# Pairing two heads per block in the matrix-memory stage of a two-model transformer kernel

**Profile.** How to read it: one execution, slowest core, us unless ns; L and a number is a source line. 1 busy time by engine, 2 the same in 40 slices (tenths; PEclk the granted TensorE clock), 3 DMA queues, 4 the chain that set the end, 5 groups by cost and what they waited for, 6 DMA issues and landing times.

```text
span 2169.1 us, 31266 instructions
## 1 busy us (share of the span) xinstructions
PE 2111.2 (97%) x12437; PEld 1793.9 (83%) x12437; DVE 1595.6 (74%) x2456; ACT 905.9 (42%) x1401; POOL 468.4 (22%) x395
## 2 busy tenths in 40 slices
PE   6999999999999999999999999999999999999998
PEld 3887778888888878899999877778888888859998
DVE  6786666799778986777988776778976675687465
ACT  3313332342333342445444546654223333365454
POOL 0001220322301010213351263233222011214301
PEclk9999999999999999999999999999999999999999
DMA  9442224446675653345766452222765552515552
GB/s 321 164 146 89 77 78 155 156 155 233 235 251 193 213 176 122 117 147 195 235 232 199 131 157 68 68 97 94 246 222 189 193 182 71 116 40 153 178 188 85
DMA packets 250248, 345.35 MB, mean 159 GB/s; under 512 B 31168, under 2 KB 181608, under 8 KB 249336
## 3 DMA queue, kind: packets, MB, share of 16 engines
q1 hardware_dynamic: 248864, 339.11, 48.3%
q10 hardware_dynamic: 1240, 4.24, 0.6%
HBM read 342.23 MB, written 1.10 MB: 158 GB/s over the span
## 4 chain that ended last, share of the span: by engine, by line
PE 87%; DVE 6%; ACT 3%; issue 2%; POOL 1%; DMA 1%; SPq 0%; DVEq 0%; POOLq 0%; ACTq 0%
PE PS L818 25%; PE PS L820 25%; PE PS L819 25%; DVE w_l L1935 2%; PE PS L1282 1%; PE PS L1099 1%; PE PS L1122 1%; PE PS L1108 1%; DVE a_l L2122 1%; DVE work L2112 1%; PE PS L1308 1%; PE PS L873 1%; PE PS L1400 1%; ACT w_h L1481 1%; PE PS L868 1%
## 5 line engine op out<-in xcount | busy, mean ns | idle before, releaser
L818 PE MATMUL PS<-a_h,w_h 128*128 128x512 f32 (+1 forms) x2560 | 878.2, 343 | 9.1 <-DVE a_l L2067 4.9
L820 PE MATMUL PS<-a_h,w_l 128*128 128x512 f32 (+1 forms) x2560 | 871.3, 340 | 0.0
L819 PE MATMUL PS<-a_l,w_h 128*128 128x512 f32 (+1 forms) x2560 | 871.2, 340 | 0.0
L1935 DVE TENSOR_TENSOR w_l<-ring,w_h 128x1024 fp32r<-128x1024 f32 (+1 forms) x406 | 519.8, 1321 | 257.3 <-ACT w_h L1481 256.5
L1481 ACT ACTIVATE w_h<-ring 128x1024 fp32r<-128x1024 f32 (+1 forms) x408 | 401.0, 1033 | 449.2 <-PE PS L820 446.2
L818 PEld LDWEIGHTS PS<-a_h,w_h 128*128 128x128 f32 x2560 | 486.1, 190 | 88.5 <-issue 32.9
L820 PEld LDWEIGHTS PS<-a_h,w_l 128*128 128x128 f32 x2560 | 486.1, 190 | 54.3
L819 PEld LDWEIGHTS PS<-a_l,w_h 128*128 128x128 f32 x2560 | 486.2, 190 | 52.4
L2709 POOL TENSOR_TENSOR hid<-hid 128x256 f32<-128x256 f32 (+1 forms) x128 | 144.0, 1129 | 384.3 <-ACT hid L1463 307.2
L1463 ACT ACTIVATE hid<-PS 128x512 f32<-128x512 f32 (+1 forms) x124 | 61.7, 501 | 300.7 <-PE PS L820 300.7
L1998 DVE CUSTOM_DVE_ANT_0 ring<-ring,work 128x1024 f32<-128x1024 f32 x132 | 172.5, 1325 | 0.7 <-DVE mod L1998 0.7
(11 more groups left out here) (248 smaller groups left out, 2870.8 us busy)
## 6 DMA issues: line engine op xcount, KB each, us to landing
ring<-in_w_ff SPq DMA_DIRECT2D x64, 1024.0 KB, 5.5
ring<-in_ffn_w SPq DMA_DIRECT2D x64, 1024.0 KB, 5.4
ring<-in_ada_w_2T SPq DMA_DIRECT2D x44, 1024.0 KB, 5.0
ring<-in_w_in SPq DMA_DIRECT2D x42, 1024.0 KB, 5.4
ring<-in_w_modT SPq DMA_DIRECT2D x28, 1024.0 KB, 5.0
ring<-in_w_mod SPq DMA_DIRECT2D x20, 1024.0 KB, 5.2
ring<-in_mlstm_w_in SPq DMA_DIRECT2D x12, 1024.0 KB, 5.7
ring<-in_w_o SPq DMA_DIRECT2D x8, 1024.0 KB, 5.3
```

The lines of the kernel that those rows point to most:

```text
L818: nc.tensor.matmul(out, stat[0], mov[0], start=start, stop=False, **kw)
L819: nc.tensor.matmul(out, stat[0], mov[1], start=False, stop=False, **kw)
L820: return nc.tensor.matmul(out, stat[1], mov[0], start=False, stop=stop, **kw)
L1935: V.tensor_tensor(w_l[:, n % 2, c], ring[:, slot_of[split_raw[n]], c], w_h[:, n % 2, c].bitcast(F32), ALU.subtract).then_inc(s_wl, 1)
```

**Starting point.**

| what | value |
|---|---|
| time, median of 3 runs | 2171.17 us (2171.03 to 2171.18) |
| span of the profiled execution, first to last instruction | 2169.1 us |
| granted TensorE clock, mean over the span | 0.995 |
| TensorE matmul (PE) busy | 2111.2 us, 97% |
| VectorE (DVE) busy | 1595.6 us, 74% |
| ScalarE (ACT) busy | 905.9 us, 42% |
| GpSimd (POOL) busy | 468.4 us, 22% |
| share of PE in the chain that ended last | 87% |
| matrix-memory stage: first scores, last transposes start | 1283.8 us, 1435.3 us |

**Task.**

```python
def _mlstm_mixer(u_ctx, u_lat, w_in, gate_b, head_norm, w_out, need_ctx):
    def project(u):
        q, k, v, o, gates = jnp.split(u @ w_in, splits, axis=-1)
        q = q.astype(F32).reshape(bsz, n, A_HEADS, A_DQK)                      # 8 heads of 64
        k = k.astype(F32).reshape(bsz, n, A_HEADS, A_DQK) * (A_DQK ** -0.5)
        v = v.astype(F32).reshape(bsz, n, A_HEADS, A_DV)                       # 8 heads of 128
        ...
    hcf, st_f = _mlstm_direction(cq, ck, cv, cf[0], cf[1], zero, need_ctx)     # context, then latents
    hlf, _ = _mlstm_direction(lq, lk, lv, lf[0], lf[1], st_f, True)
    ...
    def finish(hf, hb, o):
        hs = hf + flip(hb)
        hn = hs * lax.rsqrt(jnp.mean(hs * hs, axis=-1, keepdims=True) + NORM_EPS)
        hn = hn * head_norm.astype(F32).reshape(A_HEADS, A_DV)
        return (hn.reshape(bsz_, n, vd).astype(o.dtype) * jax.nn.sigmoid(o)) @ w_out
```

**Modification.** Blocks are reordered so that neighbours are two heads with the same query rows. Their two score products go one right behind the other, the even head on array rows 0 to 63 and the odd head on rows 64 to 127, into the same two banks as before. The next pair's scores stand behind the transposes of the first block of a pair. VectorE weighs both blocks, makes the denominators of both together, and joins both; ScalarE scales both together. Four heads' decay rows are loaded ahead, where two were, and two heads end at a time, the last two included. The first product after the stage takes both their mean squares in.

```diff
-        decay_rows = (work[:, 5, :].rearrange("p (d n) -> p d n", d=2), bias[:, :, :])
+        decay_rows = (work[:, 5, :].rearrange("p (d n) -> p d n", d=2), bias[:, :, :],
+                      hid[:, 12:14, :], hid[:, 14:16, :],
+                      work[:, 5, :].rearrange("p (d n) -> p d n", d=2), bias[:, :, :],
+                      big[:, 0:5:4, :], big[:, 1:6:4, :])
...
@@ -645,6 +648,18 @@
         def hidden_free(ph, g):
 
             return release[ph["steps"][max(g - 2, 0)]["s"] - (1 if g < 3 else 0)]
+
+        def block_of(b):
+
+            return 2 * (b // 8) + b % 2, b % 8 // 2
+
+        def ended(b, since):
+
+            return block_of(b - since)[0] if b >= since and (b - since) % 8 >= 6 else None
+
+        def sums_before(hh, ctx_pair):
+
+            return 4 * (hh // 2) + 2 * ctx_pair + hh % 2
 
         def mbuf(b):
...
                         if ph["src"] == "m" and i == 0:
-                            for ks in (range(0, 3), range(3, 8)):
+                            for ks in (range(0, 2), range(2, 4), range(4, 8)):
                                 if ks[0]:
-                                    mean_square(MH - 1)
+                                    mean_square(MH - 3 + ks[0] // 2)
                                 for k in ks:
                                     if k == KC // 2:
...
 
-                    def qk(b):
-                        hh, qt = b // 4, b % 4
-                        if b >= 2:
-                            pe.wait_ge(s_W, b - 1)
-                        c0 = 0 if qt < 2 else LAT
-                        base = HD * (hh % 2)
-                        nc.tensor.matmul(PS[:, 3 + b % 2, 0:ALL - c0],
-                                         mq[base:base + HD, hh // 2, P * qt:P * qt + P],
-                                         mk[base:base + HD, hh // 2, c0:ALL], start=True, stop=True).then_inc(s_qk, 1)
+                    def pair_qk(j):
+
+                        (hh, qt), c0 = block_of(2 * j), 0 if j % 4 < 2 else LAT
+                        if j:
+                            pe.wait_ge(s_W, 2 * j)
+                        for a in range(2):
+                            rows = slice(HD * a, HD * a + HD)
+                            mm = nc.tensor.matmul(PS[:, 3 + a, 0:ALL - c0], mq[rows, hh // 2, P * qt:P * qt + P],
+                                                  mk[rows, hh // 2, c0:ALL], start=True, stop=True)
+                        mm.then_inc(s_qk, 1)
 
                     def turn(b):
-                        nk = 4 if b % 4 < 2 else 2
+                        nk = 4 if block_of(b)[1] < 2 else 2
                         pe.wait_ge(s_P, b + 1)
                         if b >= 1:
...
 
-                    def values(pr):
-
-                        hh, ctx_pair = pr // 2, pr % 2
+                    def values(b):
+
+                        hh, qt = block_of(b)
+                        ctx_pair = qt // 2
                         k0 = 2 if ctx_pair else 0
-                        pe.wait_ge(s_mpt, 2 * pr + 2)
+                        pe.wait_ge(s_mpt, b + 1)
                         if not ctx_pair:
                             if hh >= 2:
...
                                 mm.then_inc(s_unit, 1)
 
                     n = 4 * MH
-                    qk(0)
-                    qk(1)
+                    pair_qk(0)
                     for b in range(n):
-                        if b + 2 < n:
-                            qk(b + 2)
+                        if b % 2 and b + 1 < n:
+                            pair_qk(b // 2 + 1)
                         dense(b)
                         turn(b)
-                        if b % 2 == 0 and b:
-                            values(b // 2 - 1)
-                        if b % 4 == 2 and b > 4:
-                            mean_square(b // 4 - 1)
-                    values(2 * MH - 1)
+                        if b and block_of(b - 1)[1] % 2:
+                            values(b - 1)
+                        if ended(b, 3) is not None:
+                            mean_square(ended(b, 3))
+                    values(n - 1)
                 elif kind == "s_in":
                     steps, chans = ph["steps"], dict(stays=True, n=LAT)
...
-                            load_rows(1)
+                            for hh in range(4):
+                                load_rows(hh)
                         if i == 0:
                             act.wait_ge(s_unit, u + 1)
...
+                        if b % 2 == 0:
+                            scale(b)
+                            scale(b + 1)
                         if b + 2 < n:
                             decay(b + 2)
-                        if qt == 2 and hh + 2 < MH:
-                            act.wait_ge(s_D, 4 * hh + 4)
-                            load_rows(hh + 2)
-                        if qt == 1 and hh >= 1:
-                            head_out(hh - 1)
-                        if qt == 1 and hh >= 2:
-                            norm_and_gate(hh - 2)
+                        if b == 8:
+                            act.wait_ge(s_D, 8)
+                            act.wait_ge(s_qk, 4)
+                            for hh in (4, 5, 6):
+                                load_rows(hh)
+                        if b == 16:
+                            act.wait_ge(s_qk, 8)
+                            load_rows(7)
+                        if ended(b, 2) is not None:
+                            head_out(ended(b, 2))
+                        if ended(b, 6) is not None:
+                            norm_and_gate(ended(b, 6))
                         for i in range(2):
                             t = tile_to_prepare(b, 1 + i)
                             if t is not None:
                                 round_half(ph["s"] + t, i)
-                        if qt == 3 and hh >= 1:
-                            log_variance(hh - 1)
-                        if qt == 3 and hh >= 2:
-                            round_out(hh - 2)
+                        if ended(b, 4) is not None:
+                            log_variance(ended(b, 4))
+                        if ended(b, 8) is not None:
+                            round_out(ended(b, 8))
                         if piece(b) is not None and piece(b)[0] % 2 == 0 and piece(b)[1] % 2:
                             output_gate(piece(b)[0], piece(b)[1] // 2)
                         turned(b)
-                    norm_and_gate(MH - 2)
-                    head_out(MH - 1)
-                    round_out(MH - 2)
-                    log_variance(MH - 1)
-                    norm_and_gate(MH - 1)
-                    round_out(MH - 1)
+                    for last in (head_out, log_variance, norm_and_gate, round_out):
+                        last(MH - 2)
+                        last(MH - 1)
                 elif kind == "s_in":
                     for i, st, u in steps_of(ph):
                         if i == 1:
...
-                    for b in range(n):
-                        hh, qt = b // 4, b % 4
-                        nk = ALL if qt < 2 else CTX
+
+                    def weigh(b):
+
+                        nk = ALL if block_of(b)[1] < 2 else CTX
                         dve.wait_ge(s_A, b + 1)
-                        dn, rc = den[:, b % 2, 0, :], den[:, b % 2, 1, :]
+                        dve.wait_ge(s_qk, b // 2 + 1)
+                        for d in range(2):
+                            x = mbuf(b)[:, d, 0:nk]
+                            ins = V.tensor_tensor_reduce(x, x, PS[:, 3 + b % 2, 0:nk], 1.0, 0.0, ALU.mult, ALU.add,
+                                                         den[:, b % 2, 0, d:d + 1])
+                        ins.then_inc(s_W, 1)
+
+                    def pair_denominators(j):
+
+                        hh, qt = block_of(2 * j)
+                        dn, rc = den[:, :, 0, :], den[:, :, 1, :]
+                        dve.wait_ge(s_W, 2 * j + 2)
+                        step(V.scalar_tensor_tensor(out=rc, in0=dn, scalar=-1.0, in1=dn, op0=ALU.mult, op1=ALU.max))
+                        step(V.tensor_tensor(rc, rc, tm[:, 1, qt, hh:hh + 2, :], ALU.max))
+                        V.reciprocal(rc, rc).then_inc(s_rc, 1)
+
+                    def joined(b):
+
+                        nk = ALL if block_of(b)[1] < 2 else CTX
                         x0, x1 = mbuf(b)[:, 0, 0:nk], mbuf(b)[:, 1, 0:nk]
-                        dve.wait_ge(s_qk, b + 1)
-                        for d, x in enumerate((x0, x1)):
-                            ins = V.tensor_tensor_reduce(x, x, PS[:, 3 + b % 2, 0:nk], 1.0, 0.0, ALU.mult, ALU.add,
-                                                         dn[:, d:d + 1])
-                        ins.then_inc(s_W, 1)
-                        dve.wait_ge(s_W, b + 1)
-
-                        step(V.scalar_tensor_tensor(out=rc, in0=dn, scalar=-1.0, in1=dn, op0=ALU.mult, op1=ALU.max))
-                        step(V.tensor_tensor(rc, rc, tm[:, 1, qt, hh, :], ALU.max))
```

(143 more changed lines are left out.)

**Estimate beforehand.** TensorE was taken to set the pace: 13.4 us of scores saved, less 4 us of stalls and 2 us at the start and end, some 7.5 us less in all, giving 2163.5 us, range 2158 to 2169.5 us.

**Outcome.** Slower: a run takes 0.84% more time than it did.

The kernel became slower: 2190.24 us (2189.52 to 2190.61, 4 runs) against 2171.18 us (2171.03 to 2173.09) before, a ratio of 1.0084 with a 95% interval of 1.0070 to 1.0099. That is 19.1 us more, where 7.5 us less were forecast.

A forecast was written before the change was run, and what follows sets the result against it.

The forecast's parts named there:

- Two heads' scores for the price of one: TensorE's scores: the second head of a pair is free, 8 x 1.05 + 8 x 0.62 = 13.4 us less.
- That nearly fits: Matrix-memory stage, 512-key pairs: a 6.6 us chain before handoffs nearly hides beside 7.4 us of TensorE work.
- 3 to 5 us of stalls: TensorE's added waiting over the seven places where a 512-key pair comes next, 3 to 5 us in all.
- Two dense pieces: TensorE's work beside a 512-key pair's chain: two dense pieces of 2.9 us within the 7.4 us.
- Idle time priced at its own length: TensorE's stalls: counted as 3 to 5 us plus 2 us, with no term for the clock.
- 2 us at the start and the end: Start and end of the stage: 2 us of added waiting, as two heads finish together instead of one.
- The named way to the other side: ScalarE's strict order between transposes stretches every pair by 1 us or so, 16 us in all, leaving 2174 us; slower: 0.07.

**Why the prediction was wrong.**

The forecast was 2163.5 us, 7.5 us less than before; measured were 2190.24 us, 19.1 us more. A block is 128 query rows of one head, and the change takes blocks in pairs, two heads together. A pair's chain runs from the mask on GpSimd over ScalarE and VectorE to the join on VectorE, behind which TensorE transposes; beside it TensorE has scores and pieces of dense products to do.

**Two heads' scores for the price of one: right.** The forecast took 13.4 us off TensorE from single scores of 1.05 and 0.62 us and from an attention stage whose pair takes 1.06 us. After the change a pair takes 1.06 us with 512 keys and 0.63 us with 256. The Trainium skill, "TensorE: Matmul & The Clock Gate", Part 3 on packing small matmuls, says that matmuls on different row groups of the array run at the same time; this trace agrees, 1.06 us for two against 1.05 us for one.

**"That nearly fits", with 3 to 5 us of stalls: this step failed.** The prediction summed a chain of 6.6 us (mask, exponentials, weighing, denominators, scaling, joining) against 7.4 us of TensorE work. The durations were fair, but for the denominators, which took 1.6 us instead of 0.6 at three places. The sum held only the operations the data need. It left out the operations that stand between them in each engine's program. Two of them, which the change put into new places, are the main cause. VectorE's exponent step of an ended head now stands in front of the join of the very pair in which ScalarE computes its logarithm, after the scaling, and there it waits up to 3.7 us for it; before the change it stood one block behind its logarithm, which was done over 3 us ahead of the join. With that step alone moved behind the joins the kernel took 2178.67 us, 11.6 us less. GpSimd's square of an ended head now also stands in front of the mask of a pair's second block, waiting for ScalarE's copy. With the squares alone moved behind the masks it took 2182.27 us, 8.0 us less. With both moved it took 2170.86 us: 19.4 us less, all of the 19.1 us that the change cost (the kernel before itself took 1.4 us more in this comparison than in the first), and no different from the kernel before (ratio 0.9992, 0.9982 to 1.0001). The waits of TensorE before transposes went from 2.6 us before to 26.6 us after; three of them, each in the second pair of blocks after two heads ended, are 18.2 us, and both moves bring these three to 3.9 us.

**"Two dense pieces" beside every pair: wrong at three of the seven places.** The 7.4 us of TensorE work took two pieces of 2.9 us for granted. Blocks 8, 17 and 26 are without one, so before the transposes of blocks 8, 18 and 26 stood some 4.5 us of work, less than the chain. With both moves made TensorE still waited 2.67, 1.22 and 2.52 us there, and 0.18, 1.37 and 0.27 us at blocks 10, 16 and 24, which have both pieces: 8.2 us in all, where 3 to 5 us were forecast for the seven places and the change as made had 22.5 us. No run gave the three places a second piece, so this rests on comparing places.

**Idle time priced at its own length: wrong.** The prediction counted a wait of TensorE at its length and gave no term to the clock. Behind the long waits the granted clock was 0.50, so mean squares, transposes and dense products took twice as long for some us: two mean-square passes took 1.91 us instead of 1.02. With the idle stretches at four blocks filled by matmuls of no use, and the joins no sooner, the kernel took 2182.01 us, 8.2 us less (7.0 us less in the profiled stage from its third pair of scores on): so much of the loss was clock. It does not come on top of the 19.4 us: the two moves shorten the waits, and most of the half-clock stretches go with them.

**The ledger.** From its first scores to the next stage's first product the stage went from 153.9 to 170.1 us, 16.2 more. The parts, as estimates from the traces: 21.6 us more of waiting for VectorE and ScalarE (26.6 against 5.0), 7.0 us of half clock behind four waits, 1.7 us for 3.4 us of half-clock work at the start, 13.4 us less of scores and 0.9 us less for a mean square that the change moves into the next product make 16.0. That next product takes 46.6 us instead of 44.6, in all five runs of the new order: the mean square, 0.8 us of waiting for the last rounded head, and some 0.3 us more. The remaining 0.9 us of the 19.1 are not traced; the parts before the stage and behind that product differ by more between the profiled runs.

**2 us at the start and the end: a little small.** The prediction took 2 us for the start, where a whole pair has to be weighed first, and for the end, where two heads finish together. The first transposes waited 2.6 us for the join, where TensorE had waited 0.7 us for its next scores, and the next product costs 1.1 us beyond the mean square that left the stage. That is some 3 us, and 1.7 us of half clock behind the first wait.

**The named way to the other side was close and not it.** The prediction named ScalarE's strict order, which would stretch every pair of blocks by 1 us and leave 2174 us. Order was the reason, but that of VectorE's and GpSimd's programs, above all at three pairs, and the time was 2190 us.

**What stays open.** With both moves made the stage is 4.0 us shorter than before and the next product 2.0 us longer; the 2 us that are left are too few for the runs to resolve. Waits of 3.1 us at the first pair and of 1.2 to 2.7 us at the three places with one dense piece remain, and were not pursued.

**What to carry to other kernels.**

When a change doubles the unit of work, list for each engine what is written between the new unit's steps. Check each for a wait on something later than the chain needs, above all steps that belong to another, finished unit. A sum of durations along the data is a lower bound; here the order of instructions set the time. Count the work that is to hide a chain place by place, not once for all. On a TensorE that is otherwise full, count a wait that lets the clock fall at more than its length: here 7 to 8 us on top of four waits that add up to 20.9 us.

**What the runs showed of the hardware.**

- VectorE's small denominator operation (128x4 elements) took 1.19 us instead of 0.17 where it met a mask on GpSimd: it ran from 1377.43 to 1378.62 us, the mask from 1377.34 to 1378.60. The Trainium skill, "SBUF — State Buffer", section "SBUF: two separate sides", says that GpSimd and a VectorE operation with two SBUF inputs hold one shared pair of ports in turn, for a whole instruction; these rows agree. It added 1 us to the chain at all three long waits. With the squares moved behind the masks it was gone at blocks 10 and 26 (0.16 us each) and stayed at block 18 (1.22 us).
- The length of a wait alone did not decide the fall of the clock. During the wait of 2.66 us at block 8 the granted clock fell to 0.50 in the kernel after; it stayed at 1.00 through waits of 2.67 us at the same place in the runs with the exponent step, the squares or both moved.
